# A two-layer token mixer on one core: the first weight unit in halves, the first two column pairs interleaved, dummy matmuls at the start

**Trace summary.** One profiled execution on the slowest core, in us unless ns is written; L12 is line 12 of the kernel. 1 busy time (PEld: TensorE's weight loads), 2 busy tenths in 40 slices (PEclk: granted clock), 3 DMA queues, 4 the chain that ended last, 5 costly groups with the idle time before them and its releaser, 6 DMA issues.

```text
span 2580.6 us, 35317 instructions
## 1 busy us (share of the span) xinstructions
PE 2543.7 (99%) x13936; PEld 2172.3 (84%) x13936; DVE 1939.0 (75%) x2769; ACT 1297.0 (50%) x1756; POOL 10.8 (0%) x62
## 2 busy tenths in 40 slices
PE   8999999999999999999999999999999999999998
PEld 7888888888888888888788888888888888888886
DVE  6877776887776678666666877886788887788855
ACT  7544555554455655444445554544644443444443
POOL 0000000000000000000000000000000000000000
PEclk9999999999999999999999999999999999999999
DMA  8697555788755576755567788888466668967764
GB/s 286 202 298 250 156 152 158 235 270 285 239 155 156 155 237 214 232 160 155 155 191 218 243 280 277 276 278 271 137 196 192 191 211 305 283 196 201 201 193 139
DMA packets 526519, 556.64 MB, mean 216 GB/s; under 512 B 17409, under 2 KB 453762, under 8 KB 526226
## 3 DMA queue, kind: packets, MB, share of 16 engines
q1 hardware_dynamic: 526354, 554.38, 68.8%
HBM read 552.22 MB, written 2.10 MB: 215 GB/s over the span
## 4 chain that ended last, share of the span: by engine, by line
PE 91%; DVE 6%; ACT 2%; issue 1%; DMA 0%; DVEq 0%; SPq 0%; ACTq 0%
PE ACC L482 44%; PE ACC L487 22%; PE ACC L427 6%; PE ACC L429 6%; PE ACC L428 6%; DVE WL L563 2%; PE OU L1313 1%; PE SC L1292 1%; ACT WH L554 1%; PE SC L1280 1%; PE SC L1321 1%; DVE XH L1190 1%; ACT PROB L1338 1%; DVE PROB L1368 0%; DVE MX L1371 0%
## 5 line engine op out<-in xcount | busy, mean ns | idle before, releaser
L482 PE MATMUL ACC<-XH,WH 128*128 128x512 f32 x5296 | 1689.2, 400 | 13.7 <-DVE XH L1190 11.6
L554 ACT ACTIVATE WH<-RAW 128x1024 fp32r<-128x1024 f32 (+1 forms) x852 | 898.2, 1057 | 1155.2 <-PE ACC L487 817.7
L563 DVE TENSOR_TENSOR WL<-RAW,WH 128x1024 fp32r<-128x1024 f32 (+1 forms) x852 | 1032.9, 1220 | 562.3 <-ACT WH L554 561.0
L487 PEld LDWEIGHTS ACC<-XH,WL 128*128 128x128 f32 x5296 | 997.0, 188 | 235.8
L487 PE MATMUL ACC<-XH,WL 128*128 128x256 f32 x5296 | 1042.8, 278 | 0.0
L482 PEld LDWEIGHTS ACC<-XH,WH 128*128 128x128 f32 x5296 | 813.2, 189 | 33.1 <-issue 15.0
L1978 DVE SCALAR_TENSOR_TENSOR RAWMOD<-RAWMOD,CSILU 128x1024 f32<-128x1024 f32 x192 | 233.9, 1218 | 2.4 <-DMA RAWMOD<-in_w_mod_t 2.4
L427 PE MATMUL ACC<-WH,XH 128*128 128x512 f32 x384 | 151.8, 395 | 0.8 <-DVE WL L563 0.8
L428 PE MATMUL ACC<-WL,XH 128*128 128x512 f32 x384 | 149.6, 390 | 0.0
L429 PE MATMUL ACC<-WH,XH 128*128 128x512 f32 x384 | 149.5, 389 | 0.0
L427 PE MATMUL ACC<-WH,AH 128*128 128x512 f32 x352 | 137.3, 390 | 0.0
(11 more groups left out here) (288 smaller groups left out, 1439.1 us busy)
## 6 DMA issues: line engine op xcount, KB each, us to landing
RAW<-in_w_in SPq DMA_DIRECT2D x408, 512.0 KB, 4.4
RAWMOD<-in_w_mod_t SPq DMA_DIRECT2D x192, 512.0 KB, 4.8
RAW<-in_w_up SPq DMA_DIRECT2D x176, 512.0 KB, 4.7
RAW<-in_w_out SPq DMA_DIRECT2D x96, 512.0 KB, 5.3
RAW<-in_w_down SPq DMA_DIRECT2D x88, 512.0 KB, 4.8
RAW<-in_w_mem_kv SPq DMA_DIRECT2D x32, 512.0 KB, 6.0
RAW<-in_w_branch_gla SPq DMA_DIRECT2D x32, 512.0 KB, 5.2
RAW<-in_w_branch_attn SPq DMA_DIRECT2D x16, 512.0 KB, 4.9
```

Of the source, the lines that this page charges most:

```text
L482: return pe.matmul(bank, k.WH[:, w % RING, kc, cols], x, start=tile == 0, stop=False)
L487: return pe.matmul(bank[:, 0:T], k.WL[:, w % RING, kc, cols], x[:, 0:T], start=False, stop=tile == tiles - 1)
L554: act.activation(k.WH[:, slot, :, 0:width], k.RAW[:, r % RAWS, :, 0:width], ACT.Copy).then_inc(k.hi_ready, 1)
L563: dve.tensor_tensor(k.WL[:, slot, :, 0:width], k.RAW[:, k.plan.unit_load[unit] % RAWS, :, 0:width], k.WH[:, slot, :, 0:width].bitcast(F32) ...
```

**Timings so far.**

| | us |
|---|---|
| median of 3 runs | 2581.75 |
| lowest and highest | 2581.34 and 2581.87 |
| the profiled execution, by the device | 2582.33 |
| its span, first to last instruction | 2580.6 |
| TensorE busy in the span | 2543.7 |
| VectorE busy | 1939.0 |
| ScalarE busy | 1297.0 |
| GpSimd busy | 10.8 |
| data from HBM at | 215 GB/s over the span |

**Computes.**

```python
for l in range(DEPTH):
    h = rmsnorm(x, norm_g[l])
    proj = h @ w_in[l]
    ...
    mn = rmsnorm(mem, mem_norm_g[l])
    mkv = mn @ w_mem_kv[l]
    mk = rmsnorm(mkv[..., :W_MEM].reshape(b, N_MEM, MEM_HEADS, MEM_HEAD_DIM), mem_k_norm_g[l])
    mv = mkv[..., W_MEM:].reshape(b, N_MEM, MEM_HEADS, MEM_HEAD_DIM)
    ...
    y = jnp.concatenate([y_a, y_d, y_m], axis=-1) @ w_out[l]
    x = x + y
```

**Change tried.**

**Loads.** The first weight unit and the first memory chunk are loaded as two halves each, in the order weights, gains, memory, weights, memory. Memory chunks 1, 2 and 3 move behind weight units 2, 4 and 6. The parameters, the lambdas, the token loads and the conditioning vector move one load later: the conditioning vector stands right ahead of unit 12, before it stood ahead of unit 11.

**Order of the units.** In turn 0 of `mem0` the units alternate between the two pairs: (pair 0, chunk 0), (pair 1, chunk 0), (pair 0, chunk 1) and so on. Pair 0 is then finished by unit 6 and pair 1 by unit 7.

**First unit.** `act_first_unit` and `dve_first_unit` split the first unit half by half, and TensorE waits for each half by itself.

**Norm of the memory.** The squares move to `(0, 4)`, `(0, 5)`, `(1, 1)`, `(1, 2)`, the adds of VectorE to `(0, 5)`, `(0, 6)`, `(1, 2)`, `(1, 3)`, the four sums of TensorE to `(1, 4)`, behind unit 12, and `act_rstd` to `(1, 5)`. The pairs of `mem0` are evacuated without the factor; `dve_scale_memory` multiplies all eight tiles after the stage, in two instructions of 128x1024.

**Others.** `act_small` moves to `(1, 0)`, `act_distances` to `(1, 3)`. GpSimd writes ONES first, and TensorE multiplies ONES by ONES 36 times before its first unit.

```diff
+START_WARM = 36
+MEMORY_SQUARES = ((0, 4), (0, 5), (1, 1), (1, 2))
+MEMORY_PRESUMS = ((0, 5), (0, 6), (1, 2), (1, 3))
+FIRST_ORDER = ((0, 0), (1, 0), (0, 1), (1, 1), (0, 2), (1, 2), (0, 3), (1, 3))
...
+    def load_first_unit():
+
+        rows = d["mem_t"].rearrange("(f p) t -> p f t", p=P)
+        for half, weights, memory in ((0, k.first_weights, k.first_memory),
+                                      (1, k.landed[0], k.memory_landed[0])):
+            tiles = slice(2 * half, 2 * half + 2)
+            sp.dma_start(k.RAW[:, 0, tiles, :],
+                         k.stages[0].source(0, 0)[:, tiles, :]).then_inc(weights, 16)
+            if half == 0:
+                sp.dma_start(k.PARAM[:, 0:GAINS],
+                             d["params"][:, 0:GAINS]).then_inc(k.gains_landed, 16)
+            sp.dma_start(k.Y[:, tiles, :], rows[:, tiles, :]).then_inc(memory, 16)
...
-        if r < RING:
-            load_features(d["mem_t"], k.Y, r, k.memory_landed[r])
...
+            load_first_unit()
+            continue
+        if r in (3, 5, 7):
+            load_features(d["mem_t"], k.Y, r // 2, k.memory_landed[r // 2])
...
-                if stage.name == "mem0" and (i, w) == (0, 5):
-                    pe.wait_ge(k.consts_ready, 1)
+                if stage.name == "mem0" and (i, w) == (1, 4):
+                    pe.wait_ge(k.dist_raw, 1)
                     for c in range(4):
                         presummed_sums(pe, k, 0, c)
...
-                if stage.name == "mem0" and (i, w) == (0, 5):
+                if stage.name == "mem0" and (i, w) in MEMORY_SQUARES:
+                    act_squares(act, k, 0, MEMORY_SQUARES.index((i, w)))
+                if stage.name == "mem0" and (i, w) == (1, 0):
+                    act_small(act, k)
+                if stage.name == "mem0" and (i, w) == (1, 3):
+                    act_distances(act, k)
+                if stage.name == "mem0" and (i, w) == (1, 5):
                     act_rstd(act, k, 0, chain)
-                    act_distances(act, k)
-                if stage.name == "mem0" and (i, w) == (1, 2):
-                    act_small(act, k)
...
-        if stage.rstd is not None:
+        if stage.name == "mem0":
+            dve.tensor_tensor(at(k.PR, stage.stride * j + stage.dst, 2), low, high,
+                              ALU.add).then_inc(k.evacuated, 1)
+        elif stage.rstd is not None:
...
+def dve_scale_memory(dve, k, chain):
+
+    dve.wait_ge(k.evacuated, end_pair(k.plan.s["mem0"]))
+    dve.wait_ge(k.rstd_ready, 1)
+    scale = rstd_of(k, 0).rearrange("p (a t) -> p a t", a=1).broadcast_to([P, MEM_T, T])
+    for first in (MEM_KV[0], MEM_KV[0] + MEM_T):
+        tiles = k.PR[:, first:first + MEM_T, :]
+        chain.link(dve.tensor_tensor(tiles, tiles, scale, ALU.mult))
...
+    pe.wait_ge(k.ones_ready, 1)
+    for n in range(START_WARM):
+        pe.matmul(k.ACC[:, 0, 0:P], k.ONES[:, :], k.ONES[:, :], start=True, stop=True)
```

More of the change, by code:

```diff
@@ L322, in wait_from_zero, with interleaved, turn_order @@
         engine.wait_ge(sem, value)
+def interleaved(stage, i):
+    return stage.name == "mem0" and i == 0
+def turn_order(stage, i):
+    if interleaved(stage, i):
+        return FIRST_ORDER
+    return [(b, q) for b in range(stage.body) for q in range(stage.per_pair)]
 def stage_turns(stage, body):
@@ L613, in act_token_stage, with act_first_unit, dve_first_unit @@
                               k.TOKS[:, 8 + b:9 + b], k.TOKS[:, 16 + b:17 + b], k.tok_rstd)
+def act_first_unit(act, k):
+    act.wait_ge(k.first_weights, 16)
+    act.activation(k.WH[:, 0, 0:2, :], k.RAW[:, 0, 0:2, :], ACT.Copy).then_inc(k.first_high, 1)
+    act.wait_ge(k.gains_landed, 16)
+    act.wait_ge(k.first_memory, 16)
+    gain = k.preps["mem0"].gain(k)
+    for f in range(2):
+        last = act.activation(k.XH[:, f, 0:T], k.Y[:, f, :], ACT.Copy, scale=gain[:, f:f + 1])
+    last.then_inc(k.first_input, 1)
+    act.wait_ge(k.landed[0], 16)
+    act.activation(k.WH[:, 0, 2:4, :], k.RAW[:, 0, 2:4, :], ACT.Copy).then_inc(k.hi_ready, 1)
+    act.wait_ge(k.memory_landed[0], 16)
+    for f in range(2, 4):
+        last = act.activation(k.XH[:, f, 0:T], k.Y[:, f, :], ACT.Copy, scale=gain[:, f:f + 1])
+    last.then_inc(k.hi_input, 1)
+def dve_first_unit(dve, k):
+    gain = k.preps["mem0"].gain(k)
+    for half, high, split, inputs, ready in (
+            (0, k.first_high, k.first_split, k.first_input, k.first_ready),
+            (1, k.hi_ready, k.split_ready, k.hi_input, k.xh_ready)):
+        tiles = slice(2 * half, 2 * half + 2)
+        dve.wait_ge(high, 1)
+        dve.tensor_tensor(k.WL[:, 0, tiles, :], k.RAW[:, 0, tiles, :],
+                          k.WH[:, 0, tiles, :].bitcast(F32), ALU.subtract).then_inc(split, 1)
+        dve.wait_ge(inputs, 1)
+        for f in range(2 * half, 2 * half + 2):
+            last = dve.scalar_tensor_tensor(out=k.XH[:, f, T:2 * T], in0=k.Y[:, f, :],
+                                            scalar=gain[:, f:f + 1],
+                                            in1=k.XH[:, f, 0:T].bitcast(F32), op0=ALU.mult,
+                                            op1=ALU.subtract)
+        last.then_inc(ready, 1)
 def token_bank(k, stage, j, b):
@@ L2163, in program_scalar @@
     tables()
-    for w in range(RING):
-        act_split(act, k, s["mem0"], 0, w)
-        act_input_chunk(act, k, p["mem0"], w)
+    act_first_unit(act, k)
+    act_split(act, k, s["mem0"], 0, 1)
+    act_split(act, k, s["mem0"], 0, 2)
+    act_input_chunk(act, k, p["mem0"], 1)
+    act_split(act, k, s["mem0"], 0, 3)
+    act_input_chunk(act, k, p["mem0"], 2)
     act.wait_ge(k.eps_ready, 1)
@@ L2199, in program_vector @@
     dve_start(dve, k, chain)
-    for w in range(RING):
-        dve_split(dve, k, s["mem0"], 0, w)
-        dve_input_chunk(dve, k, p["mem0"], w)
+    dve_first_unit(dve, k)
+    dve_split(dve, k, s["mem0"], 0, 1)
+    dve_split(dve, k, s["mem0"], 0, 2)
+    dve_input_chunk(dve, k, p["mem0"], 1)
+    dve_split(dve, k, s["mem0"], 0, 3)
+    dve_input_chunk(dve, k, p["mem0"], 2)
     products("mem0")
     dve_small(dve, k, chain)
+    dve_scale_memory(dve, k, chain)
     dve_key_squares(dve, k, 0)
```

83 lines of the change are left out of this document (53 added, 30 removed).

**After the run.** The edit hardly moved the run time (+0.23%).

The changed kernel took 2588.17 us (median of 8 runs, 2587.28 to 2589.91), the kernel before 2581.81 us in the same comparison (8 runs, 2581.34 to 2584.49): a ratio of 1.0023, with a 95% interval of 1.0013 to 1.0032. It is 6 us slower. The prediction was 2587.2, slower by 5.5. The profiled execution took 2588.47 us, 6.14 more than that of before.

The account below looks back on a forecast made before the run. TensorE, busy 99% of the span, was taken as the bound, with DMA the other resource. Unit 21's delay of 5.6 us (3.8 up to VectorE's takeover, 1.8 net scaling) gave 2587.2 us, range 2580.5 to 2590.3.

Parts of the forecast that it names:

- The start: At unit 0: dummies end at 11.2 us, full clock gains 1.7 us, all lying in the wait behind unit 12.
- Moved at no cost: Extra DMA issues, turn 0 evacuations and act_distances cost nothing; 1 to 2 us lost at unit 8 would stay inside the wait.
- Unit 12's weights: In the DMA queue: the same bytes stand ahead, so the split of unit 12 starts at 40.63 us as before.
- From there to unit 13: act_small, splits, squares and adds follow unit 12's split; unit 13 starts at 54.2 instead of 50.86, 3.3 us later.
- The clock: At unit 13: the clock falls in the gap behind unit 12, costing 1.9 us (bounds 0 and 3.8).
- VectorE's chain: Up to the sums for x: takeover 3.8 us later, scaling net +1.8, so unit 21 starts 5.6 us later.
- Sum: Whole kernel: 5.6 us onto the profiled 2582.33; against the median 2581.75 plus 5.5, rounded, 2587.2 us.
- The clock didn't hold: Rival at the gap behind unit 12: the clock holds, +3.7 us, 2585.4; chance 0.17.
- the weights came later and not earlier: Rival at unit 12: its weights land earlier, so not slower; at best -0.8 us, 2580.9; chance 0.12.
- faster: Rival: both waits go, 1.7 at the start, 4.6 and 1.9 of clock at unit 21; 2573.5; chance 0.05.
- The moved sums did not find their adds ready: Rival at the moved sums: they find their adds ready, dummies may outlast the data, net nothing, 2581.7; chance 0.03.
- The worse case: Rival: half clocks last over 3.7 us or another wait comes in; up to 1.6 us more at both places, 2590; chance 0.08.

Follow-up runs that it names:

- e1: The changed kernel with 1 dummy matmul in place of 36 ahead of unit 0; ratio to the kernel before 1.0021.
- e2: The kernel before with only the memory's norm, act_small and the scaling moved as in the change, its start and order untouched; ratio 1.0016.
- e5: The changed kernel with act_small four splits later, behind the split of unit 16; by the ratios 4 us faster than the changed kernel.
- e4: The changed kernel with 6 dummy matmuls ahead of each of the third and fourth memory sums; ratio to the kernel before 1.0013.
- e3: The changed kernel with the scaling of keys and values and the key squares moved behind VectorE's adds of x; ratio to the kernel before 1.0007.
- e7: The kernel before with only the squares and adds of x moved from mem1 into mem0; ratio to the kernel before 0.9975.
- e6: The changed kernel with the memory's norm moved forward, its four sums behind unit 8, and only the keys scaled afterwards; ratio to the kernel before 0.9996.
- e8: The changed kernel with the memory's norm moved forward and the squares and adds of x moved into mem0; ratio to the kernel before 0.9982.

**Why the prediction was right, point by point.**

- **The start.** Predicted: dummies to 11.2, gain 1.7, all of it inside the wait. Measured: 10.46 in the profile of the result, 11.1 to 12.1 in five others with the same 36. All lie within the bounds of 9.3 to 17.5. That the gain is swallowed is shown by e1. The prediction's "whether the first matmul comes at 7 or at 17 us changes nothing" went a little too far: by its own numbers unit 12 would end at 53.3 after a start at 17, and with 1.5 us of sums behind it unit 13 would start at 54.8 and not at 54.2. No run starts later than 12.1.
- **Waits on the way.** "Moved at no cost" named unit 8 (pair 0's evacuation) with 1 to 2 us that would stay inside the wait. It was 1.2 us, and 1.1 us more came at unit 4 for a split that I had not named. So unit 12 ended at 49.65, 2.2 us later than the 47.5 predicted. All of it was inside, as TensorE had 3.5 us of waits left behind unit 12.
- **Unit 12's weights.** Predicted 40.6, since the bytes ahead of them are the same. Measured 41.53 in the changed kernel and 40.27 in e2. With the old start the step was right to 0.4 us. With the new one the DMA moved less between 4 and 8 us, where my sum took the queue to be full.
- **From there to unit 13.** Predicted 13.6 us (40.63 to 54.2). Measured 13.8 (41.53 to 55.30) and 13.7 in e2. This chain was the main step, and it held. e5 shows that it needs `act_small`; that it starts from unit 12's split is seen in e2 beside the changed kernel (split 1.26 us apart, unit 13 1.36). So unit 13 was 4.4 us late instead of 3.3, by the term for the landing.
- **The clock.** Predicted 1.9 us on unit 13. Measured 4.45 - 2.79 = 1.7, and e4 shows cause and place.
- **VectorE's chain.** Predicted 3.8 + 1.8 = 5.6 at unit 21. Measured: VectorE's takeover of chunk 1 went from 58.75 to 63.51, +4.8, and unit 21 +6.6, so the scaling's net 1.8 was exact. e3 shows that this chain decides. Behind unit 21 the half clock took 0.2 us less than before (unit 21 to unit 22: 4.51 against 4.73).
- **Sum.** 5.6 became 6.3 at the landmark and 6.1 in the profiled time. The difference of 0.7 is 1.1 at unit 13 (0.9 of it the landing), less 0.2 of the clock on unit 13 and 0.2 on unit 21. The total of 2587.2 is 1.0 us under the median of 2588.17. The runs of the changed kernel spread over 2.6 us, so the total alone is no test of the steps; the starts above are.

The rivals fell. The clock didn't hold, the weights came later and not earlier, and neither wait was removed. For the second wait and its clock the rival "faster" had 4.6 + 1.9 us; e7, which removes it, gained 4.6 at unit 21 and 6.3 at the landmark. The moved sums did not find their adds ready. The worse case (another wait comes in) was true in kind and cost nothing.

The estimate by the Trainium skill ("ScalarE: Activation LUTs", "What ACT_TABLE_LOAD costs") would have added 2.8 us to `act_small`. In the changed kernel it again took 4.73 us (42.61 to 47.34) with two loads of 1.28, so here too the trace doesn't agree.

**What to carry to other kernels.**

Before speeding up the start of a pipeline, follow the engine to its first wait behind it: a gain only counts if that wait moves too. Work that is put off to clear the way (here the norm) is charged again at the chain that it lands in, and a block of other work right behind the transfer that this chain starts from adds its length to it (4.73 us here, of which e5 gave back 4.6 at unit 13). On the way, read every wait in the neighbourhood: the one left alone here (3.0 us and its clock) was worth 6.3 us at the landmark, four times what 33 dummies alone brought (1.6).

**What the runs showed that was not expected.**

- The dummies, the same 36 each time, ended at 10.5 to 12.1 us in six profiles (unit 0 of the changed kernel, e3, e4, e5, e6, e8), 1.6 us apart, about as much as the gain sought (1.7). The clock rises at a different moment: from 4 to 6 us TensorE ran 20 of their records in the changed kernel and 11 in e3.
- Between 1000 and 1100 us, with a wait of 2.9 us in it, the clock was 0.93 in some executions and 0.97 in others, and 5 us gained at 88 us arrived as 2.4 us in one profile (e3). For effects under 0.2% a landmark behind the changed region says more than the total time.
- With six small matmuls of 128x128 (twelve records) ahead of each of the last two sums, 0.9 us of waits were left in the gap and the clock stayed at 1.00 (e4); with 3.5 us of waits and none of them it fell to 0.50.
